# The sample value product in plain float32 on four 32-column tiles, and the attention loop written out for all eight pairs

## The chip, the cores and the metric

The kernel is one launch on one core of a Trainium2 chip. It is written engine by engine: TensorE (PE), VectorE (DVE), ScalarE (ACT), GpSimd (POOL) and SyncE (SP) each have their own instruction list, and semaphores order them against each other. The metric is device time in microseconds (us); lower is better. The kernel before took 1691.83 us, the median of three runs (1688.19 to 1693.17). About 0.3% (5 us) is what a measurement of this kernel can tell from no change.

## The reference, cut to what matters

One inference step of a decoder layer is computed for 256 prompt tokens and for 8 sample tokens (one token for each of 8 sequences, with 1024 past positions in 8 pages of 128 rows each). The stages are a joint input projection, forgetting attention for the prompt, forgetting attention for the samples over the paged cache, a causal depthwise convolution of width 31, a merge of the two branches, and a mixture of 32 experts. All data is float32. The part that the change touches is the last line of the sample attention:

```
k_past = cache_k[page_table].reshape(DB, past, N_HEADS, HEAD_DIM)
v_past = cache_v[page_table].reshape(DB, past, N_HEADS, HEAD_DIM)
...
p = softmax(q . k_all * scale + bias)            # 8 sequences, 16 heads, 1024 + 1 positions
return jnp.einsum('bhqk,bkhd->bqhd', p, v_all)   # the value product
```

For one sequence the value product takes the probabilities of 16 heads over 1025 positions and the values of 1025 positions by 1024 columns (16 heads of 64).

## The kernel before, in words

After the projections PE, DVE, ACT and POOL go through a loop of eight rounds. Round i handles two things that have nothing to do with each other: the prompt attention of head pair i (`head_pair`, heads 2i and 2i+1), and the sample value product of sequence i (`values`). DVE works on a third thing in the gaps, the depthwise convolution (`conv_rounds`: passes of `scalar_tensor_tensor` over 128 x 227 to 255 elements, lines L1259 and L1265, four rounds of six passes in each of the eight loop rounds). After eight loop rounds the stage is done; the merge projections (L555 again), the router and the experts follow, and none of them starts before it.

**The value product before.** PE multiplies in the 32-bit format F32R. The kernel does not rely on F32R to keep all bits, so each factor is split into a high and a low part, each stored as F32R. ACT rounds each page to its high part (`values_high`, L1003, 128x1024). The low part is page minus high part; POOL makes it for pages 0, 1, 3, 5 and 7 (`values_low`, L497) and DVE for pages 2, 4 and 6 (L1311). POOL also splits the probabilities (`probs_parts`, L486 to L490). PE then runs, for each page, high and low parts and two halves of 512 columns, one matmul with 32 output rows (16 high and 16 low heads, L644): 36 for a sequence with the new token. All 36 write the same 32 output rows of two PSUM banks:

```
lhs = p_parts[par][:, g, :]
parts = (v_hi[:, g % 4, :], v_lo[:, NPG * par + g, :])
...
last = mm(pb[5 + half][0:2 * H, :], lhs, v[:, half * 512:(half + 1) * 512],
          start=(g == 0 and k == 0), stop=(g == NPG and k == 1))
```

**The order in a round.** PE: the score matmuls of both heads (L670 to L674), pages 0 to 3, `turn_own_heads` for the sequence before (L658, 8 matmuls), pages 4 and 5, the transposes of the probabilities (L684), pages 6, 7 and the new token, and the prompt's value matmuls (L692, L693). DVE: the low part of page 2, mask and row maxima of both heads (L1317 to L1320), a convolution round, the reciprocals of the row sums (L1324), the low parts of pages 4 and 6 among three more convolution rounds, a copy of the turned heads (L1333), and the masking of the own heads (L1337) once the value product is done. ACT: exponentials (L1009), scaling (L911), copies, high parts and the staging of q, k, v and decay rows for the pair after next (`stage`). The loops run over registers (`Fori`), so each address is computed from a loop register, and q, k and v of a pair are first copied to a fixed place.

**Pages.** SP loads a value page into a ring buffer once the buffer is freed by PE's last matmul on it (`load_pages`, L278). The first weight chunk of the attention projection is loaded before the loop's pages, the other three after `v_mm` of the last sequence (L358 to L360). After the projections SP streams the expert weights (L364), each chunk into a place that PE's expert matmuls (L818, L837) have freed.

Of the kernel before, what the change touches and what calls it, by code (L numbers as in the profile page):

```python
# [6 lines left out]
F32R = mybir.dt.float32r  # L7
# [13 lines left out]
V_LOW_POOL = (0, 1, 3, 5, 7)  # L21
V_LOW_DVE = (2, 4, 6)
# [8 lines left out]
u_sig conv_done uout_turned uout_copied conv_stored p_parts_done prompt_read scores_mm row_stats  # L31
exps probs_done turned_mm probsT_copied oT_copied v_mm att_done v_hi_done v_low_pool v_low_dve
v_page_used pair_staged smp_out own_masked own_turned mean_mm centred squares var_mm var_done
# [9 lines left out]
def trunk_step(nc, x_prompt, x_sample, cache_k, cache_v, cache_logf, state_conv, page_table,  # L43
# [46 lines left out]
    with ExitStack() as ctx:  # L90
# [10 lines left out]
        places = {}  # L101

        def placed(name, shape):
            places[name] = nc.sbuf_base
            return sb(name, shape)

        def parts_at(name, shape, tensor, col):

            return nc.alloc_sbuf_tensor_at(name, shape, F32R, offset=-(-places[tensor] // 32) * 32 + 4 * col)

        ring = placed("ring", [P, 12, 2048])
        proj = placed("proj", [P, SEC * CH])
        xT = sb("xT", [P, KT, TOK])
        v_nat = placed("v_nat", [P, NT, D])
        S_smp = sb("S_smp", [P, NPG + 1, SH])
        lf = placed("lf", [P, NPG, SH])
        lf_after = placed("lf_after", [P, NPG, SH])
# [12 lines left out]
        small = placed("small", [P, 448])  # L130
        own_mask = sb("own_mask", [2 * H, H])
# [27 lines left out]
        q_st = [asc[:, 0:256], lf_cols[:, 0:256]]  # L159
        k_st = [asc[:, 256:512], lf_cols[:, 256:512]]  # L160
        v_st = [a.rearrange("p (t c) -> p t c", c=P) for a in (asc[:, 512:768], lf_cols[:, 512:768])]
        decay = [a.rearrange("p (h a c) -> p h a c", h=2, c=P) for a in (asc[:, 768:1536], la_cols[:, 0:768])]

        p_parts = [parts_at(f"p_parts{i}", [P, NPG, 2 * H], ("lf", "lf_after")[i], 768) for i in range(2)]
        p_new = parts_at("p_new", [P, 2, 2 * H], "small", 384)

        v_new = parts_at("v_new", [P, 2, D], "ring", 2048)
        v_hi = parts_at("v_hi", [P, 4, D], "ring", 2048 * 2)
        v_lo = parts_at("v_lo", [P, 16, D], "ring", 2048 * 4)
# [4 lines left out]
        own_heads = proj[0:2 * H, 2 * CH:2 * CH + D]  # L174
# [60 lines left out]


        K_USES, V_USES = NS, NS // 2

        def value_page(par, g):

            return ring[:, 4 + 4 * par + g // 2, (g % 2) * D:(g % 2 + 1) * D]

        def v_low_count(s, g):

            if g in V_LOW_DVE:
# [1367 lines left out]
```

## Time and profile before

| | |
|---|---|
| median of 3 runs | 1691.83 us (1688.19 to 1693.17) |
| the profiled execution, its own time | 1694.44 us |
| its span in the trace | 1692.7 us |
| PE busy | 1542.9 us (91%) |
| DVE busy | 746.8 us (44%) |
| ACT busy | 339.1 us (20%) |
| POOL busy | 204.4 us (12%) |
| DMA | 552.93 MB, mean 327 GB/s over the span |
| chain that ended last | PE 49%, SP's queue 16%, DMA 15%, DVE 10%, DVE's queue 7% |

The page's busy shares are means over stages with different limits. The loop of eight rounds lies between 280 and 506 us of the span; before it come the projections and the key products, after it the merge (to about 640 us) and the experts (to about 1675 us). In the trace a float32 matmul appears as two TensorE instructions, one F32R matmul as one. The granted clock is given as a share of 2.4 GHz: 1.00 is the upper level, 0.50 the lower (1.2 GHz), and a figure between is a stretch with both.

### The profile page before, as it was taken

The numbers are of one execution on the slowest core, as the hardware profiler recorded it, in microseconds if no ns is written. First come the engines' busy times: TensorE is split into PE (matmuls) and PEld (weight loads), VectorE is DVE, ScalarE is ACT, GpSimd is POOL, SyncE is SP. The second block draws the span as 40 slices with busy tenths as digits, with TensorE's granted clock in tenths as the row PEclk, the third lists the DMA queues.
The fourth block names the chain that finished last, engine by engine and source line by source line (L and its number), as shares of the span: only waits on it lengthen the run. The fifth ranks groups of instructions, "written<-read, shape, count | busy, mean of one in ns | idle before, by whom it ended". The sixth has DMA issues, their size and how long they took to land.

```text
span 1692.7 us, 22634 instructions
## 1 busy us (share of the span) xinstructions
PE 1542.9 (91%) x7136; PEld 750.9 (44%) x7136; DVE 746.8 (44%) x1423; ACT 339.1 (20%) x631; POOL 204.4 (12%) x135
## 2 busy tenths in 40 slices
PE   8998995788779978999999999999999999999995
PEld 6876783344338863333333333333333333333332
DVE  0598979898972142323232323223232232322325
ACT  1120115454523011111111111111111111111111
POOL 1345405454530000000000000000000000000000
PEclk9799997776868987999999999999999999999997
DMA  9699993344207724999999999999999999999992
GB/s 284 212 359 383 362 328 112 125 154 144 99 23 245 270 100 177 397 419 416 419 418 418 419 415 420 417 418 419 416 419 416 418 419 416 419 416 419 418 416 102
DMA packets 152590, 552.93 MB, mean 327 GB/s; under 512 B 21702, under 2 KB 63199, under 8 KB 117724
## 3 DMA queue, kind: packets, MB, share of 16 engines
q1 hardware_dynamic: 151262, 549.10, 82.9%
q10 hardware_dynamic: 1294, 3.42, 0.5%
q8 instruction: 16, 0.26, 0.1%
q14 instruction: 18, 0.15, 0.0%
HBM read 549.03 MB, written 4.40 MB: 327 GB/s over the span
## 4 chain that ended last, share of the span: by engine, by line
PE 49%; SPq 16%; DMA 15%; DVE 10%; DVEq 7%; issue 3%; ACT 1%; POOL 0%; ACTq 0%; POOLq 0%
PE pb L818 17%; SPq L364 14%; DMA ring<-in_w_gate_up 12%; PE pb L555 9%; PE pb L837 5%; DVEq L1164 3%; PE pb L783 3%; DVE proj L1265 3%; PE pb L801 3%; DVEq L1201 3%; DVE proj L1259 3%; PE pb L644 2%; DMA ring<-in_w_down 1%; PE pb L826 1%; DVE S_smp L1195 1%
## 5 line engine op out<-in xcount | busy, mean ns | idle before, releaser
L818 PE MATMUL pb<-ring,v_nat 128*64 128x512 f32 x2176 | 518.2, 603 | 13.5 <-DMA ring<-in_w_gate_up 12.0
L837 PE MATMUL pb<-ring,proj 128*64 128x512 f32 x1088 | 252.4, 602 | 16.2 <-DMA ring<-in_w_down 14.1
L818 PEld LDWEIGHTS pb<-ring,v_nat 128*64 128x64 f32 x2176 | 139.5, 137 | 273.5 <-issue 239.1
L555 PE MATMUL pb<-xT,ring 128*128 128x264 f32 x1024 | 236.9, 393 | 12.2 <-DMA ring<-in_w_in 11.9
L555 PEld LDWEIGHTS pb<-xT,ring 128*128 128x128 f32 x1024 | 197.5, 194 | 49.9 <-issue 12.3
L1491 DVE TENSOR_TENSOR proj<-pb,asc 128x256 f32<-128x256 f32 x136 | 48.1, 416 | 343.8 <-PE pb L826 343.8
L910 ACT COPY v_nat<-pb 128x512 f32<-128x512 f32 (+1 forms) x110 | 64.3, 587 | 587.4 <-PE pb L783 353.0
L837 PEld LDWEIGHTS pb<-ring,proj 128*64 128x64 f32 x1088 | 74.6, 138 | 188.2 <-issue 125.6
L1521 DVE TENSOR_TENSOR xT<-xT,pb 128x264 f32<-128x264 f32 x280 | 101.3, 423 | 69.5 <-PE pb L801 69.3
L910 ACT COPY proj<-pb 128x512 f32<-128x512 f32 (+3 forms) x96 | 43.6, 456 | 404.7 <-PE pb L555 217.9
L497 POOL TENSOR_TENSOR v_lo<-ring,v_hi 128x1024 fp32r<-128x1024 f32 x40 | 103.6, 2600 | 113.7 <-ACT v_hi L910 113.2
L1481 DVE COPY proj<-pb 128x512 f32<-128x512 f32 x34 | 23.5, 692 | 183.0 <-PE pb L818 183.0
L1259 DVE SCALAR_TENSOR_TENSOR proj<-proj,cw (+15 forms) x120 | 100.4, 840 | 2.5 <-issue 1.6
L783 PE MATMUL pb<-proj,v_nat 128*64 128x512 f32 x420 | 98.3, 604 | 0.8 <-DVE v_nat L1476 0.8
L644 PE MATMUL pb<-v_lo,p_parts 128*32 128x512 f32 x128 | 50.1, 480 | 51.8 <-DVE v_lo L1311 49.8
L472 POOL TENSOR_TENSOR ring<-ring 128x1024 f32<-128x1024 f32 x32 | 79.5, 2488 | 129.6 <-DMA ring<-q_scratch 52.6
L801 PE MATMUL pb<-lf,v_nat 64*128 64x264 f32 x560 | 82.5, 413 | 4.8 <-DVE xT L1521 3.9
L801 PEld LDWEIGHTS pb<-lf,v_nat 64*128 64x128 f32 x560 | 48.5, 187 | 64.0 <-DVE xT L1521 32.1
L1476 DVE TENSOR_SCALAR v_nat<-asc 128x64 f32 (+3 forms) x108 | 20.4, 246 | 123.7 <-PE pb L783 123.4
L1265 DVE SCALAR_TENSOR_TENSOR proj<-proj,cw 128x239 f32<-128x239 f32 (+13 forms) x112 | 74.3, 663 | 0.0
L910 ACT CAST v_hi<-ring 128x1024 fp32r<-128x1024 f32 x64 | 63.5, 1044 | 0.1
L1195 DVE TENSOR_REDUCE S_smp<-ring 128x1024 f32 x48 | 58.2, 1212 | 3.2 <-issue 3.2
(261 smaller groups left out, 1245.9 us busy)
## 6 DMA issues: line engine op xcount, KB each, us to landing
ring<-in_w_gate_up SPq DMA_DIRECT2D x272, 1024.0 KB, 20.1
ring<-in_w_down SPq DMA_DIRECT2D x136, 1024.0 KB, 23.9
ring<-in_cache_k SPq DMA_DIRECT2D x64, 512.0 KB, 6.3
ring<-in_cache_v SPq DMA_DIRECT2D x64, 512.0 KB, 4.7
ring<-in_w_in SPq DMA_DIRECT2D x28, 1024.0 KB, 8.9
ring<-q_scratch SPq DMA_DIRECT2D x8, 512.0 KB, 8.6
ring<-in_w_attn_proj SPq DMA_DIRECT2D x4, 1024.0 KB, 9.5
ring<-in_w_conv_proj SPq DMA_DIRECT2D x4, 1024.0 KB, 5.0
```

The source lines that it names most:

```text
L364: sp.dma_start(ring[:, place, :].rearrange("p (t n) -> p t n", t=2), src).then_inc(full[place], 16)
L497: nc.gpsimd.tensor_tensor(v_lo[:, NPG * par + g, :], value_page(par, g), v_hi[:, g % 4, :], ALU.subtract).then_inc(sem["v_low_pool"], 1)
L555: last = mm(pb[m % 2][:, 0:TOK], w[:, k, (m % 2) * P:(m % 2 + 1) * P], src[:, k, :], start=(k == 0), stop=(k == KT - 1))
L644: last = mm(pb[5 + half][0:2 * H, :], lhs, v[:, half * 512:(half + 1) * 512], start=(g == 0 and k == 0), stop=(g == NPG and k == 1))
L783: last = mm(pb[3][half * CAP:(half + 1) * CAP, :], sel[:, t, :], h_nat[:, t, half * 512:(half + 1) * 512], start=t == 0, stop=t == NT - 1)
L801: last = mm(pb[b][:, 0:TOK], out_sb[r, q * P:(q + 1) * P], selT[r, :], start=True, stop=True)
L818: last = mm(pb[b][half * CAP:(half + 1) * CAP, :], lhs, ring[:, place, c0:c0 + 512], start=c == 0, stop=c == KT - 1)
L837: last = mm(pb[2][half * CAP:(half + 1) * CAP, :], act_buf[:, 2 * k + t, :], ring[:, place + k, c0:c0 + 512], start=k == 0 and t == 0, sto ...
L910: return nc.scalar.copy(out, in_)
L1259: stt(acc, proj[:, bass.ds(u0, SEQ - d)], w_d, acc, ALU.mult, ALU.add)
L1265: stt(late[:, d:], proj[:, bass.ds(u0, n)], w_l, late[:, d:], ALU.mult, ALU.add)
L1521: tt(accT[:, k, :], accT[:, k, :], pb[b][:, 0:TOK], ALU.add)\
```

## The change

The value product is computed in plain float32. There are no high and low parts: ACT's rounding of pages, POOL's and DVE's subtractions and POOL's split of the probabilities are gone. Each page is used from the ring as it was loaded. Two pages with two halves each go to four column tiles of 32 output rows: page parity and half select the tile. The new token is one more row of a zero-padded 128-row page (`v_nat[:, 2, :]`) on the first two tiles. There are 18 float32 matmuls for a sequence. The window of `S_smp` that is loaded holds the 16 heads of two sequences, and a mask (`own_mask`) picks the rows of the own one.

The own heads are then [128, 512] instead of [32, 1024]: one DVE instruction on 128x512 replaces two on 32x512, four matmuls with two columns replace eight with one, and the turned heads of sequence i are copied one round later. The two parities of sequences alternate between PSUM banks 5 and 6. The loop is written out for all eight rounds on every engine and on SP, addresses are constants, and q, k and v of a pair are read in place; only the decay rows are still staged. SP loads the four chunks of the attention projection between the pages of sequences 2 to 5. POOL builds the masks and the zero page before its key products.

```
-V_LOW_POOL = (0, 1, 3, 5, 7)
-V_LOW_DVE = (2, 4, 6)
...
-            load_w(proj_w[0][:, :, 0:256], SEC, 0)
-            with sp.Fori(1, NS // 2) as i:
-                for par in range(2):
-                    for r in range(4):
-                        load_pages(vpages, i * 2 + par, r, 4 + 4 * par + r,
-                                   i + K_USES if par == 0 else i)
-            sp.wait_ge(sem["v_mm"], NS)
-            for c in range(1, 4):
-                load_w(proj_w[0][:, :, 256 * c:256 * (c + 1)], SEC, c)
+            for s in range(2, NS):
+                for r in range(4):
+                    load_pages(vpages, s, r, 4 + 4 * (s % 2) + r, s // 2 + (0 if s % 2 else K_USES))
+                if s < 6:
+                    load_w(proj_w[0][:, :, 256 * (s - 2):256 * (s - 1)], SEC, s - 2)
...
+            pool.wait_ge(sem["smp_products"], 1)
+            nc.gpsimd.memset(v_nat[:, 2, :], 0.0)
+            pool.drain().then_inc(sem["v_padded"], 1)
             with pool.Fori(0, NS // 2) as i:
                 for par in range(2):
                     key_products(i * 2 + par, par, i)
-
-
-            pool.wait_ge(sem["bias_mm"], 1)
-
-            def probs_parts(i, par):
...
-            def values_low(s, par, pages):
...
+            def values(s, rounds):
+
+                out, window = pb[5 + s % 2], slice(s // 2 * 2 * H, (s // 2 + 1) * 2 * H)
+                for r in rounds:
+                    if r == 0 and s >= 2:
+                        pe.wait_ge(sem["own_masked"], s - 1)
+                    if r < 4:
+                        buf = 4 + 4 * (s % 2) + r
+                        pe.wait_ge(full[buf], 32 * (s // 2 + 1) + (0 if s % 2 else 32 * K_USES))
+                    for g in (2 * r, 2 * r + 1):
                         for half in range(2):
...
+                            cols = slice(half * 512, (half + 1) * 512)
+                            q = 2 * (g % 2) + half
+                            if g <= NPG:
+                                v = v_nat[:, 2, cols] if g == NPG else \
+                                    ring[:, buf, (g % 2) * D + half * 512:(g % 2) * D + (half + 1) * 512]
+                                last = mm(out[32 * q:32 * q + 32, :], S_smp[:, g, window], v,
+                                          start=r == 0, stop=g >= NPG - 1)
+                    last.then_inc(free[buf] if r < 4 else sem["v_mm"], 1)
...
-            def head_pair(i, j):
-
-                par = j % 2
+            def head_pair(i):
+
+                par = i % 2
...
-                values(i, par, range(0, 4))
-                turn_own_heads(i)
-                values(i, par, range(4, 6))
+                values(i, range(0, 2))
+                if i:
+                    turn_own_heads(i - 1)
+                values(i, range(2, 3))
...
-                values(i, par, range(6, NPG + 1))
-                pe.wait_ge(sem["oT_copied"], i + 1)
+                values(i, range(3, 5))
+                if i:
+                    pe.wait_ge(sem["oT_copied"], i)
...
-            def values_high(s, par, n_par, pages, before=None):
...
-                    values_low(V_LOW_DVE[0])
...
+            for i in range(NS):
+                tile, j = i // 4 * 3 + 2, i % 4
...
+                conv_rounds(tile, 3, range(4 * j, 4 * j + 1))
+                dve.wait_ge(sem["exps"], i * 2 + 2)
+                v.reciprocal(psums, psums).then_inc(sem["row_stats"], 1)
+                conv_rounds(tile, 3, range(4 * j + 1, 4 * j + 4))
+                if j == 3:
+                    conv_end(tile, 3)
+                if i:
+                    keep_sample(i - 1)
+                dve.wait_ge(sem["v_mm"], i + 1)
+                tt(own_heads.rearrange("p (h d) -> p h d", d=HD),
+                   pb[5 + i % 2][:, :].rearrange("p (h d) -> p h d", d=HD),
+                   own_mask[:, i % 2, :].unsqueeze(2).to_broadcast([P, H // 2, HD]), ALU.mult)\
+                    .then_inc(sem["own_masked"], 1)
```

On PE, at the end of a round, before (a round with odd number; L644 is the value product, L692 and L693 are the prompt's value matmuls of first one head and then the other):

```order
L644 MATMUL pb<-v_lo,p_parts_50 32x512 [waits v_low_pool]
L644 MATMUL pb<-v_lo,p_parts_50 32x512
L644 MATMUL pb<-v_new,p_new 32x512 [waits v_hi_done]
L644 MATMUL pb<-v_new,p_new 32x512
L644 MATMUL pb<-v_new,p_new 32x512 [waits v_low_pool]
L644 MATMUL pb<-v_new,p_new 32x512
L692 MATMUL pb<-asc,lf 64x256 [waits probsT_copied,oT_copied]
L693 MATMUL pb<-asc,lf 64x128
L692 MATMUL pb<-asc,lf 64x256 [waits probsT_copied]
L693 MATMUL pb<-asc,lf 64x128
```

The same place of the changed kernel (L580 is the value product, L625 and L626 are the prompt's value matmuls):

```order
L580 MATMUL pb<-ring,S_smp 32x512 [waits full7]
L580 MATMUL pb<-ring,S_smp 32x512 x3
L580 MATMUL pb<-v_nat,S_smp 32x512 x2
L625 MATMUL pb<-asc,v_nat 64x256 [waits probsT_copied]
L626 MATMUL pb<-asc,v_nat 64x128
L625 MATMUL pb<-asc,v_nat 64x256 [waits probsT_copied]
L626 MATMUL pb<-asc,v_nat 64x128
```

The waits for the low and high parts are gone from PE's list; what is left there is the wait for the loaded page.

On DVE, from the end of one round to the start of the next, before (L1265 is the last convolution pass of the round, L1333 the copy of the turned heads, L1337 the masking, L1311 the low part of a page, L1317 to L1320 mask and row maxima):

```order
L1265 SCALAR_TENSOR_TENSOR proj<-proj,cw 128x233
L1332 REGISTER_ALU
L1333 ISA [waits own_turned]
L1333 COPY o_smp<-pb 128x8
L1337 TENSOR_TENSOR proj<-pb,own_mask 32x512 [waits v_mm]
L1337 TENSOR_TENSOR proj<-pb,own_mask 32x512
L1310 ISA
L1311 TENSOR_TENSOR v_lo<-ring,v_hi 128x1024 [waits v_hi_done]
L1316 ISA
L1317 TENSOR_TENSOR asc<-pb,cmask 128x384 [waits scores_mm]
L1319 TENSOR_REDUCE small<-asc 128x1
L1320 TENSOR_REDUCE small<-asc 128x1
```

The same place of the changed kernel (L1162 the last convolution pass, L1201 the copy, L1222 the masking, L1208 to L1211 mask and row maxima):

```order
L1162 SCALAR_TENSOR_TENSOR proj<-proj,cw 128x233
L1201 COPY o_smp<-pb 128x4x2 [waits own_turned]
L1222 TENSOR_TENSOR proj<-pb,own_mask 128x512 [waits v_mm]
L1208 TENSOR_TENSOR asc<-pb,cmask 128x384 [waits scores_mm]
L1210 TENSOR_REDUCE small<-asc 128x1
L1211 TENSOR_REDUCE small<-asc 128x1
```

One low part stood between the masking and the next round's scores (two more stand inside the round, and five on POOL); in the changed kernel none is left on either engine, and the register and address instructions (ISA, REGISTER_ALU) of the loop are gone too.

## Rows read from the trace of the kernel before

**Rows 1.** Stages: us, PE, PEld, DVE, ACT, POOL busy (count), clock, DMA share, GB/s.
```profile
280.57:505.97 225.40, 173.57 (x671) 90.96 (x670) 198.83 (x302) 109.23 (x234) 104.66 (x62) 0.73 0.34 113
930.00:1660.00 730.00, 698.68 (x3367) 243.81 (x3363) 209.75 (x569) 107.81 (x171) 0.00 (x0) 1.00 1.02 417
```

**Rows 2.** Chain of waits in one round: start us, us, what.
```profile
323.94 1.24 DVE v_lo L1311
325.22 4.61 PE pb L644 x10
```

**Rows 3.** Waits, 280 to 506 us: total us, times, longest.
```profile
PE pb L644 <- DVE v_lo L1311: 49.8, 8, 8.1
```

**Rows 4.** Timeline of POOL and DVE: start us, us, engine, line, what.
```profile
285.96 2.47 POOL L497 TENSOR_TENSOR v_lo<-ring,v_hi 128x1024 fp32r<-128x1024 f32 x1 [8.17 <-ACT v_hi L910]
286.10 2.60 DVE L1259 SCALAR_TENSOR_TENSOR proj<-proj,cw  x1
```

**Rows 5.** Timeline of DVE with POOL idle, start us, us.
```profile
325.08 0.47 DVE L1259 SCALAR_TENSOR_TENSOR proj<-proj,cw  x1
...
327.65 0.48 DVE L1259 SCALAR_TENSOR_TENSOR proj<-proj,cw  x1 [0.20 <-issue]
```

**Rows 6.** Timeline of POOL's first key product, and of DVE at the loop's start.
```profile
58.28 4.64 POOL L472 TENSOR_TENSOR ring<-ring 128x1024 f32<-128x1024 f32 x2 [52.62 <-DMA ring<-q_scratch]
...
264.93 2.40 DVE L1259 SCALAR_TENSOR_TENSOR proj<-proj,cw 128x242 f32<-128x242 f32 x1
...
280.57 0.55 DVE L1317 TENSOR_TENSOR asc<-pb,cmask 128x384 f32<-128x384 f32 x1
...
282.89 0.41 DVE L1255 TENSOR_SCALAR proj<-proj,cw,cpar  x1
```

**Rows 7.** Timeline of DVE and PE at the loop's end.
```profile
504.70 1.27 DVE L1337 TENSOR_TENSOR proj<-pb,own_mask 32x512 f32<-32x512 f32 x2
...
513.85 6.86 PE L714 MATMUL pb<-proj,ones_after 128*128 128x264 f32 x16
```

**Rows 8.** Timeline of PE at the upper clock.
```profile
302.31 0.66 PE L692 MATMUL pb<-asc 128*64 128x256 f32 x4
302.79 0.27 PE L693 MATMUL pb<-asc 128*64 128x128 f32 x1
...
303.11 0.49 PE L670 MATMUL pb<-lf 64*128 64x128 f32 x2
...
307.46 0.81 PE L644 MATMUL pb<-v_hi,p_parts 128*32 128x512 f32 x2
...
491.42 1.94 PE L658 MATMUL pb<-ones_after,proj 32*128 32x1 f32 x16
...
495.17 0.82 PE L684 MATMUL pb<-ident,asc 128*128 128x128 f32 x6
```

**Rows 9.** Timeline of PE at the lower clock.
```profile
329.75 1.13 PE L692 MATMUL pb<-asc,lf 128*64 128x256 f32 x4
...
331.24 0.79 PE L670 MATMUL pb<-asc 64*128 64x128 f32 x2
...
339.10 1.42 PE L644 MATMUL pb<-v_hi,p_parts 128*32 128x512 f32 x2
```

**Rows 10.** Timeline of PE: float32, 512 columns, the whole array.
```profile
233.95 1.02 PE L612 MATMUL pb<-lf,ones_after 128*128 128x512 f32 x2
...
234.81 1.02 PE L613 MATMUL pb<-lf_after,ones_after 128*128 128x512 f32 x2
```

**Rows 11.** Chain: float32, 512 columns, two 64-column tiles.
```profile
692.01 3.43 PE pb L818 x16
```

**Rows 12.** Stretches of 2 us, columns as in rows 1.
```profile
322.00:324.00 2.00, 0.00 (x0) 0.00 (x0) 1.85 (x3) 0.00 (x0) 1.14 (x1) 0.51 0.01 4
...
342.00:344.00 2.00, 2.00 (x9) 0.97 (x8) 1.93 (x6) 2.00 (x3) 0.08 (x1) 0.87 0.00 0
```

**Rows 13.** Waits of SP's queue, 500 to 1000 us, as in rows 3.
```profile
SPq L364 <- PE pb L818: 174.1, 68, 44.9
```

More of the change, by code:

```diff
@@ L6 @@
 F32 = mybir.dt.float32
-F32R = mybir.dt.float32r
 I32 = mybir.dt.int32
@@ L473, in key_products @@
                                             qb[par], ALU.mult).then_inc(sem["prodP_full"], 1)
+            for par in range(2):
+                first, second, third, fourth = (
+                    ident[:, 32 * a + 16 * par + 8 * (a % 2):32 * a + 16 * par + 8 * (a % 2) + 8] for a in range(4))
+                nc.gpsimd.tensor_tensor(own_mask[:, par, :], first, second, ALU.add)
+                fence()
+                nc.gpsimd.tensor_tensor(own_mask[:, par, :], own_mask[:, par, :], third, ALU.add)
+                fence()
+                nc.gpsimd.tensor_tensor(own_mask[:, par, :], own_mask[:, par, :], fourth, ALU.add)
+            nc.gpsimd.memset(half_rows[:, :], 0.0)
+            for a in range(4):
+                fence()
+                nc.gpsimd.memset(half_rows[32 * a:32 * a + 32, a % 2:a % 2 + 1], 1.0)
+            fence()
+            pool.wait_ge(sem["smp_products"], 1)
+            nc.gpsimd.memset(v_nat[:, 2, :], 0.0)
+            pool.drain().then_inc(sem["v_padded"], 1)
             with pool.Fori(0, NS // 2) as i:
@@ L653, in turn_own_heads @@
             def turn_own_heads(s):
                 pe.wait_ge(sem["own_masked"], s + 1)
[L656 to L658 removed]
+                if s:
+                    pe.wait_ge(sem["smp_out"], s)
+                for j in range(4):
+                    last = mm(pb[7][:, 2 * j:2 * j + 2], own_heads[:, j * P:(j + 1) * P], half_rows[:, :],
@@ L989, in _, with softmax_pair @@
             store_section(6, tiles=range(6, 8))
-            def values_high(s, par, n_par, pages, before=None):
-                for g in pages:
-                    buf = 4 + 4 * par + g // 2
-                    if g % 2 == 0:
-                        act.wait_ge(full[buf], n_par * 32 + (32 * K_USES + 32 if par == 0 else 32))
-                    act.wait_ge(sem["v_page_used"], s * NPG + (g + 1))
-                    if g >= 4 or before is not None:
-                        of, old = (s, g - 4) if g >= 4 else (before, g + 4)
-                        name, count = v_low_count(of, old)
-                        act.wait_ge(sem[name], count)
-                    copy(v_hi[:, g % 4, :], value_page(par, g)).then_inc(sem["v_hi_done"], 1)
-            def softmax_pair(i, par, n_par, staging=True, ahead=True):
+            def softmax_pair(i):
                 for hh in range(2):
```

221 lines of the change are left out of this document (49 added, 172 removed).

## The prediction

> **What bounds the kernel now.** I read the stages first, then the chain of waits inside the loop of eight rounds, the waits there, and at last single instructions on the timeline. The loop runs from the first mask on DVE at 280.57 us [rows 6] to the end of the last masking, 504.70 + 1.27 = 505.97 us [rows 7]. That is 225.4 us, 28.2 us a round. In it DVE is busy 198.83 us and PE 173.57 us, and POOL works 104.66 us [rows 1]. In the chain a round goes from convolution passes to DVE's low part of a page (1.24 us) and from there to PE's last ten value matmuls (4.61 us) [rows 2]. PE waits 49.8 us in the loop for DVE's low parts, once in each round [rows 3]. So DVE sets the end of a round, PE finishes it, and the next round's scores come behind.
>
> DVE is slow for a reason that the timeline shows. While POOL runs a subtraction of 2.47 us, a convolution pass that starts beside it takes 2.60 us [rows 4]. With POOL idle the same pass is in flight for 0.47 us, and a whole round of six passes with its fence goes from 325.08 to 327.65 us, 2.57 us [rows 5]. One POOL instruction stretches one DVE pass about sixfold, and POOL has five of them in each round.
>
> The experts' stage is bound by the weights that it reads: DMA share 1.02 from 930 to 1660 us [rows 1]. Its stream starts when PE releases places: SP waits there 174.1 us for PE's expert matmuls [rows 13]. So an earlier start of the experts moves everything behind it.
>
> **The change, part by part.** I work against the profiled execution, 1694.44 us, which is 2.6 us above the median of the runs.
>
> *DVE's round.* Out go three low parts a round and all of POOL's subtractions, so no pass is stretched. What is left: mask and maxima of two heads, 280.57 to 282.89, 2.3 us [rows 6]; four convolution rounds of 2.57 us [rows 5], 10.3 us; reciprocals and one small copy, two instructions at most as long as a pass, together 0.5 us [rows 5]; the masking, one instruction with 512 columns where two took 1.27 us [rows 7], 0.65 us. The sum is 13.8 us. Twice in the loop a tile group of the convolution ends, six short adds; I put each at 2.0 us, under a round of six passes. Eight rounds: 8 x 13.8 + 4 = 114 us instead of 225.4, 111 us less, if nothing else becomes the bound.
>
> *PE's round.* At the upper clock: scores from 303.11 to 307.46, 4.35 us; prompt values from 302.31 to 303.11, 0.8 us; transposes 0.82 us; turned heads with half of the 16 passes that took 1.94 us, 1.0 us [rows 8]. The value product is new. A float32 matmul is two passes, and one pass of 512 columns on the whole array takes (234.81 - 233.95) / 2 = 0.43 us [rows 10]. Nothing in the trace runs float32 on four tiles. From above it costs 36 passes one behind the other, 15.5 us; from below all four tiles run at once, and the two busiest have 5 matmuls, 10 passes, 4.3 us. The nearest row is the expert matmul on two 64-column tiles: 16 passes in 3.43 us, 0.21 us each, exactly half of the whole-array pass [rows 11]. Two tiles overlap fully, so I take full overlap of four, 4.3 us, and keep 15.5 for the range. PE's round is then 4.35 + 0.8 + 0.8 + 1.0 + 4.3 = 11.3 us, under DVE's 13.8. At the lower clock the scores take 7.9 us (331.24 to 339.10) and the prompt values 1.5 us (329.75 to 331.24) [rows 9]; doubled, the rest is 1.6 + 1.9 + 8.6, and the round is 21.4 us, over DVE's.
>
> *The clock.* PE's granted clock is 0.73 over the loop [rows 1], about half of the time at either level. It fell to 0.50 after PE had been idle, and at 342 to 344 us, after PE had been busy again from 325.22 us on, it came back [rows 2, 12]. In the changed loop PE idles some 2 us in a round of 13.8 at the upper level and not at all at the lower. With half of the time at each level a round takes 2 / (1/13.8 + 1/21.4) = 16.8 us if every slow stretch delays DVE, and 14.8 us by PE's work alone (11.3 and 21.4). I take 15.3, nearer to the lower end, because the long waits that PE has now (up to 8.1 us [rows 3]) are gone. That costs 8 x 1.5 = 12 us of the 111.
>
> *The start and the end of the loop.* Between 264.93 and 276 us four DVE instructions of about 2.4 us stand beside POOL's first subtractions, of which the first is shown [rows 6]; each falls to about 0.4. With the low part of 1.24 us [rows 2] that stood ahead of the first mask, the loop starts some 9 us earlier. At the end PE needed 7.9 us from the last masking to the mean of the convolution (505.97 to 513.85 [rows 7]), because its last value matmuls came late. In the changed order the last product is done while DVE still convolves; behind the masking only 8 turned-head passes remain, 1.9 us at the lower clock. That is 6 us.
>
> *What costs nothing.* POOL's masks and zero page stand before its key products, where POOL is idle for 52.62 us [rows 6]. ACT loses its roundings, which were no bound. Written-out code drops register work on DVE, which the passes hid. Pages: the DMA share of 0.34 over 225.4 us [rows 1] is 77 us of transfers; three more chunks add under 10 us, and 87 us in a loop of 126 us leaves room. Without that cover a round could not be under 87/8 = 11 us, still below the others. The new wait of ACT for the zero page stands far behind POOL's memset.
>
> *Sum.* 111 - 12 + 9 + 6 = 114 us: 1694.4 - 114 = 1580 in a profiled execution, 1578 us for the median.
>
> **The rivals.**
>
> *The clock stays at the lower level* for the whole loop. For: the stretch from 322 to 342 us [rows 12]. Against: PE would then work without a gap, and it is in such stretches that the level rose before. 21.4 us a round cost 61 us of the 126: 1694.4 - 65 - 2.6 = 1627 us.
>
> *Matmuls start in order across tiles.* If a matmul's second pass must wait for its first on the same tile, and the next tile's first pass may not start ahead of it, only two passes are ever in flight, and a value matmul costs 0.43 us however many tiles there are: 18 x 0.43 = 7.7 us, a round of 14.7 us at the upper and 28.2 us at the lower clock. With half of the time at each, 19.3 us: 44 us lost, 1610 us. Against: in the program the second head's L692 stands behind the first head's L693, and yet all four passes of L692 begin before the first L693, at 302.31 and 302.79 us [rows 8]; different column tiles don't wait for each other there. The Trainium skill, in "TensorE: Matmul & The Clock Gate" (Part 3, The mechanism), says of matmuls on tiles that they are "pc-monotone in start AND end", which is this rival; those rows do not agree with it.
>
> *No overlap of four tiles.* 36 passes in a row make PE's round 22.5 us at the upper clock: 126 - 70 = 56 us gained, 1636 us. At the lower clock it is 31 + 12.8 = 43.8 us, and the loop is 240 us longer than with 13.8: 1694.4 - 126 + 240 - 2.6 = 1806 us, slower than before. The place is the value product on PE; it decides from 13.8 + 126/8 = 29.5 us a round. For it: no row shows four float32 tiles. Against: rows 11, and dense work has raised the clock.
>
> *The gain doesn't reach the end.* If the weight stream ended when it ends now, the time would stay at 1692 us. Against: SP's waits for PE [rows 13].
>
> **How the numbers follow.** My forecast, rounds of 13.8 to 17.5 us, 1560 to 1600 us: 71%. Lower clock throughout, 1600 to 1628: 12%. In order across tiles, 1610: 8%. No overlap at the upper clock, 1636: 4%; at the lower, slower: 4%. No gain: 1%. The range is 1559 to 1628 us. It takes in the first three cases but for some 10 in 100 at their edges, and leaves out the last three. About 0.3% (5 us) is what can be told from no change: faster by more 94%, within 2%, slower 4%.
>
> **What would show it.** In the changed profile DVE's passes should take about 0.47 us throughout the loop, and no POOL instruction should stand in it. Rounds, read from mask to mask, should be 13.8 us where the clock is 1.00 and up to 21 where it is 0.50. The value product should take about 0.11 us a pass at the upper clock; 0.21 would be the order across tiles, 0.43 no overlap. The stages from the mean on should be as long as now. A loop of over 160 us would make the forecast wrong, and so would experts that wait longer for weights than now.

## The result, and the profile after

The changed kernel takes 1554.24 us (median of 4 runs, 1550.53 to 1558.36), the kernel before 1692.5 us beside it: a ratio of 0.919, 95% interval 0.916 to 0.922. The forecast was 1578 us with a range from 1559 to 1628. The direction is right, the gain is larger than forecast, and the time lies 5 us below the range. The two profiled executions are 1694.44 and 1552.75 us, so 141.7 us are to be explained where 114 were forecast.

The loop and the experts' stage in the profile after, with the columns of [rows 1] (us, busy time and count of PE, PEld, DVE, ACT and POOL, clock, DMA share, GB/s):

```profile
267.83:374.13 106.30, 98.79 (x618) 46.30 (x618) 98.97 (x270) 49.73 (x159) 2.70 (x5) 0.96 0.74 278
930.00:1540.00 610.00, 575.58 (x2775) 201.90 (x2771) 176.87 (x475) 89.06 (x142) 0.00 (x0) 0.99 0.98 402
```

The loop went from 225.4 to 106.3 us, 13.3 us a round. PE and DVE are each busy for 93% of it. POOL, 104.66 us before, does next to nothing. The clock is 0.96 where it was 0.73.

DVE and PE where the loop begins and where it ends, on the timeline after (start us, us, engine, line, what; [rows 5 to 7] answer to them):

```profile
265.82 2.10 DVE L1195 TENSOR_REDUCE small<-S_smp 128x128 f32<-128x1152 f32 x1
267.83 0.56 DVE L1208 TENSOR_TENSOR asc<-pb,cmask 128x384 f32<-128x384 f32 x1
...
274.87 0.48 DVE L1156 SCALAR_TENSOR_TENSOR proj<-proj,cw 128x254 f32<-128x254 f32 x1
...
277.34 0.48 DVE L1156 SCALAR_TENSOR_TENSOR proj<-proj,cw 128x253 f32<-128x253 f32 x1
...
279.81 0.69 DVE L1222 TENSOR_TENSOR proj<-pb,own_mask 128x512 f32<-128x512 f32 x1
...
373.45 0.68 DVE L1222 TENSOR_TENSOR proj<-pb,own_mask 128x512 f32<-128x512 f32 x1
...
375.10 3.81 PE L648 MATMUL pb<-proj,ones_after 128*128 128x264 f32 x16
```

The first mask starts at 267.83 instead of 280.57, 12.7 us earlier. A convolution round of six passes takes 2.47 us (274.87 to 277.34), close to the 2.57 us that it took before with POOL idle [rows 5]. Behind the last masking (374.13) the mean follows after 1.0 us instead of 7.9, and takes 3.81 us instead of 6.86 [rows 7]. So the 141.7 us are: the loop 119.1, its earlier start 12.7, its end 6.9, the mean 3.1, together 141.8. Everything behind the mean is as long as it was. SP's queue still waits for PE's expert matmuls, 172.5 us from 375 to 930 us where it was 174.1 [rows 13]:

```profile
SPq L325 <- PE pb L752: 172.5, 67, 45.1
```

One round of PE on the timeline after, where before the long waits of [rows 3] stood (start us, us, engine, line, what; in brackets the idle time before it and what ended it):

```profile
323.01 1.92 PE L580 MATMUL pb<-ring,S_smp 128*32 128x512 f32 x16
324.87 1.05 PE L590 MATMUL pb<-half_rows,proj 128*128 128x2 f32 x8
325.85 1.07 PE L580 MATMUL pb<-ring,S_smp 128*32 128x512 f32 x8
327.24 1.24 PE L616 MATMUL pb<-ident,asc 128*128 128x128 f32 x6 [0.33 <-ACT asc L845]
328.41 1.07 PE L580 MATMUL pb<-ring,S_smp 128*32 128x512 f32 x8
329.30 1.03 PE L580 MATMUL pb<-v_nat,S_smp 128*32 128x512 f32 x4
330.25 0.66 PE L625 MATMUL pb<-asc,v_nat 128*64 128x256 f32 x4
...
331.06 0.48 PE L603 MATMUL pb<-proj 64*128 64x128 f32 x2
...
335.68 0.64 PE L580 MATMUL pb<-ring,S_smp 128*32 128x512 f32 x4
```

From one round's first value pass to the next, 323.01 to 335.68, PE is idle for 0.33 us. This round of 12.67 us is a short one; its neighbours take 13.2 us. The value passes of pages cost 0.11 us each on average: 16 take 1.86 us (323.01 to 324.87), 8 take 0.89. They start in groups of four, one on each tile, and a group takes 0.43 to 0.47 us. The passes of the new row, which fill two tiles, take 0.24 us each. The scores go from 331.06 to 335.68. PE no longer waits for DVE's low parts; its one wait in the loop is for the probabilities that ACT scales (total us, times, longest):

```profile
PE pb L616 <- ACT asc L845: 5.5, 7, 0.9
```

The clock at the start of the loop and in the rest of it, columns as above:

```profile
268.00:272.00 4.00, 4.00 (x20) 1.29 (x23) 3.67 (x12) 1.97 (x8) 0.00 (x0) 0.50 0.00 0
272.00:276.00 4.00, 4.00 (x28) 1.22 (x22) 3.85 (x11) 2.35 (x6) 0.00 (x0) 0.83 0.66 220
276.00:280.00 4.00, 4.00 (x24) 2.21 (x20) 3.85 (x11) 2.13 (x7) 0.00 (x0) 1.00 0.86 328
280.00:374.00 94.00, 86.49 (x554) 41.40 (x552) 87.30 (x238) 43.14 (x138) 2.57 (x5) 0.98 0.77 291
```

The loop begins at the lower level (1.2 GHz), rises within its first round and stays at the upper one: 0.98 over the last seven rounds. I had forecast half of the time at each level.

### The profile page after: what moved, and what is told of

It is laid out like the page before. It is cut to its first block, busy times and chain, and to the rows that moved or that the text cites. A ratio compares the mean times of both kernels' runs of the same rounds, so it can differ in the third digit from the quotient of the medians.

```text
span 1550.3 us, 21492 instructions
## 1 busy us (share of the span) xinstructions
PE 1451.7 (94%) x7056; PEld 695.3 (45%) x7056; DVE 638.0 (41%) x1389; ACT 271.7 (18%) x542; POOL 89.2 (6%) x73
## 4 chain that ended last, share of the span: by engine, by line
PE 41%; SPq 27%; DMA 16%; DVE 6%; DVEq 5%; issue 3%; ACT 1%; POOL 0%; ACTq 0%; POOLq 0%
SPq L325 25%; PE pb L752 13%; DMA ring<-in_w_gate_up 13%; PE pb L494 10%; PE pb L771 5%; DVEq L1099 3%; PE pb L717 2%; DVEq L1065 2%; PE pb L735 2%; DMA ring<-in_w_down 1%; PE pb L760 1%; PE pb L580 1%; DVE proj L1156 1%; DVE S_smp L1093 1%; DVE proj L1162 1%
## 5 line engine op out<-in xcount | busy, mean ns | idle before, releaser
L494 PE MATMUL pb<-proj,ring 128*128 128x264 f32 x256 | 57.4, 386 | 1.0 <-DVE proj L1267 1.0
L717 PEld LDWEIGHTS pb<-proj,v_nat 128*64 128x64 f32 x420 | 30.4, 139 | 61.7 <-issue 60.8
L1156 DVE SCALAR_TENSOR_TENSOR proj<-proj,cw 128x255 f32<-128x255 f32 (+14 forms) x120 | 56.0, 470 | 2.1
L494 PEld LDWEIGHTS pb<-proj,ring 128*128 128x128 f32 x256 | 48.5, 190 | 9.6 <-DVE proj L1267 1.4
L1162 DVE SCALAR_TENSOR_TENSOR proj<-proj,cw 128x239 f32<-128x239 f32 (+13 forms) x112 | 50.8, 454 | 0.0
```

The lines of the kernel that those rows point to most:

```text
L494: last = mm(pb[m % 2][:, 0:TOK], w[:, k, (m % 2) * P:(m % 2 + 1) * P], src[:, k, :], start=(k == 0), stop=(k == KT - 1))
L717: last = mm(pb[3][half * CAP:(half + 1) * CAP, :], sel[:, t, :], h_nat[:, t, half * 512:(half + 1) * 512], start=t == 0, stop=t == NT - 1)
L1156: stt(acc, proj[:, bass.ds(u0, SEQ - d)], w_d, acc, ALU.mult, ALU.add)
L1162: stt(late[:, d:], proj[:, bass.ds(u0, n)], w_l, late[:, d:], ALU.mult, ALU.add)
```

## The experiments

My theory before the runs: POOL's stretching of DVE's passes was the loop, and with it gone the clock stays up too. The rivals: the value product by itself, the written-out code, the earlier weights, or DVE alone as the bound. The kernel before took 1700 to 1702 us beside the experiments (1692.5 above), so a run is compared by its ratio, or in its trace from the first mask to the start of the mean of the convolution. That stretch is 233.3 us before and 107.3 after; the changed kernel profiled once more (e9_after) has 105.4, so 2 us there tell nothing by themselves, and the first mask, too, varies by 2 us among runs that do the same ahead of it:

| run | ratio to before | 95% interval | first mask, us | mean starts, us | between, us | clock there |
|---|---|---|---|---|---|---|
| before | 1 | | 280.6 | 513.8 | 233.3 | 0.73 |
| after | 0.919 | 0.916 to 0.922 | 267.8 | 375.1 | 107.3 | 0.96 |
| e2_before_no_pool_low | 0.940 | 0.937 to 0.943 | 272.5 | 413.6 | 141.1 | 0.99 |
| e1_pool_busy | 0.958 | 0.955 to 0.961 | 280.2 | 450.4 | 170.2 | 0.78 |
| e3_before_written_out | 0.997 | 0.996 to 0.999 | 277.9 | 515.6 | 237.7 | 0.70 |
| e5_few_values | 0.922 | 0.918 to 0.925 | 269.9 | 389.6 | 119.7 | 0.79 |
| e6_one_tile | 0.945 | 0.941 to 0.949 | 268.4 | 425.9 | 157.5 | 0.99 |
| e7_late_weights | 0.914 | 0.910 to 0.917 | 269.5 | 376.8 | 107.3 | 0.96 |
| e8_row_tiles | 0.915 | 0.912 to 0.918 | 268.0 | 377.4 | 109.4 | 0.88 |
| e4_conv_less | 0.915 | 0.911 to 0.919 | 268.3 | 373.8 | 105.5 | 0.98 |
| e9_after | 0.915 | 0.913 to 0.918 | 268.6 | 374.0 | 105.4 | 0.98 |
| e10_order | 0.914 | 0.911 to 0.917 | 268.3 | 371.2 | 102.9 | 0.98 |
| e11_act_mask | 0.913 | 0.911 to 0.916 | 270.3 | 371.5 | 101.2 | 0.98 |
| e12_act_mask_rows | 0.913 | 0.911 to 0.916 | 270.1 | 371.1 | 101.0 | 0.96 |

**POOL taken out of the kernel before.** The edit:

```diff
-                    nc.gpsimd.tensor_tensor(v_lo[:, NPG * par + g, :], value_page(par, g), v_hi[:, g % 4, :],
-                                            ALU.subtract).then_inc(sem["v_low_pool"], 1)
+                    pool.sem_inc(sem["v_low_pool"], 1)
...
-                        parts = (v_hi[:, g % 4, :], v_lo[:, NPG * par + g, :])
+                        parts = (v_hi[:, g % 4, :], v_hi[:, g % 4, :] if g in V_LOW_POOL else v_lo[:, NPG * par + g, :])
...
```

> The kernel before with POOL's five subtractions of low parts per sequence left out (the low product of those pages is taken of the rounded page a second time, so PE has as many matmuls as before); ACT's rounding, DVE's three subtractions and the high and low products stay. Port theory: DVE's passes fall from 0.84 and 0.66 us to about 0.47 and 0.45 and its three subtractions to about 1.1 us, a round goes from 28 to about 18 us (2.3 + 10.3 + 3.3 + 1.5 of DVE), the loop from 225 to about 145, the time to about 1612 us. Rival (PE with its high and low products and its lower clock bounds the loop): PE's round of 21 us at the lower clock keeps the loop at 170 or more, and the time above 1635 us. Second rival (POOL has no part in it): within 5 us of 1692.

Measured: the mean starts at 413.6 instead of 513.8, 100 us of the 139 that the change brought up to that place, with every matmul and rounding of the value product still there. Two stretches of this run, columns as above:

```profile
307.00:325.00 18.00, 17.16 (x91) 9.84 (x90) 16.98 (x39) 15.19 (x35) 2.47 (x5) 1.00 0.69 234
325.00:343.00 18.00, 17.26 (x90) 9.79 (x89) 16.32 (x41) 15.31 (x35) 1.41 (x6) 1.00 0.68 234
```

DVE is busy nearly throughout rounds of 17.5 us (passes of 0.47 us, low parts of 1.23), as the port theory said. From the first mask to the end of the last masking the loop takes 139 us where the theory had 145; the rest of the 100 us is an earlier first mask (8 us) and a mean that follows the last masking 6 us sooner. The clock is 1.00 in these rounds, with the old value product on PE. The rival with PE as the bound (170 us or more in the loop) falls: its 21 us a round were a PE at the lower clock. The edit also frees PE from waiting for POOL's low parts themselves, but that wait was 2.0 us in the whole loop before, where the wait for DVE's low parts was 49.8 [rows 3].

The other 38 us, from this run to the changed kernel, no run takes apart. DVE's work alone would account for them: three low parts of 1.23 us and a masking of two instructions instead of one are 4.3 us a round, and a round is 4.2 us longer than in the changed kernel. That is an estimate, and not shown.

**POOL put back into the changed kernel.** The edit:

```diff
+            pool.wait_ge(sem["bias_mm"], 1)
+            for i in range(NS):
+                pool.wait_ge(sem["scores_mm"], i * 2 + 1)
+                for g in range(5):
+                    nc.gpsimd.tensor_tensor(lf_cols, proj[:, 0:D], proj[:, D:2 * D], ALU.subtract)
+                    fence()
...
```

> The changed kernel with five subtractions of 128x1024 on POOL in each of the eight rounds, into a buffer that nothing reads in the loop; nothing else is changed, so the value product stays as it is. Port theory (the two engines stretch each other, and taking POOL out of the loop is what shortened DVE's round): beside 12.4 us of POOL (5 x 2.47) DVE finishes some 5 passes at about 2.5 us, and the rest of its 12.5 us of work (about 10 us) follows undisturbed, so a round goes from 13.2 to about 22.5 us, the loop from 106 to about 180, the time to about 1630 us; and since PE then waits some 10 us in each round, its clock falls as it did in the loop before. Rival (the shorter round comes from the value product alone, and POOL's passes run beside DVE without a price): the loop stays at 106 us and the time within 5 us of 1554.

Measured: the mean starts 75 us later than in the changed kernel, 12.4 us of it ahead of the first mask, where the first of POOL's eight groups of five stands (265.65 to 278.02). POOL and DVE in one round on the timeline, columns as above:

```profile
339.00 12.31 POOL L459 TENSOR_TENSOR lf<-proj 128x1024 f32<-128x1024 f32 x5 [11.02 <-PE pb L615]
...
341.26 0.56 DVE L1217 TENSOR_TENSOR asc<-pb,cmask 128x384 f32<-128x384 f32 x1 [1.07 <-PE pb L615]
...
344.05 2.55 DVE L1171 SCALAR_TENSOR_TENSOR proj<-proj,cw 128x228 f32<-128x228 f32 x1
346.52 2.57 DVE L1165 SCALAR_TENSOR_TENSOR proj<-proj,cw 128x244 f32<-128x244 f32 x1
349.01 2.54 DVE L1171 SCALAR_TENSOR_TENSOR proj<-proj,cw 128x228 f32<-128x228 f32 x1
351.48 0.46 DVE L1165 SCALAR_TENSOR_TENSOR proj<-proj,cw 128x244 f32<-128x244 f32 x1
```

Beside POOL a convolution pass takes as long as POOL's instruction; the pass behind the last of them takes 0.46 us again. DVE's mask, which has one input in PSUM, keeps its 0.56 us. The Trainium skill, "SBUF — State Buffer" (Who interferes with whom), says that a DVE instruction with two SBUF inputs contends with a GpSimd instruction that reads SBUF; these rows agree: the passes are stretched, and the mask, with one of its two inputs in SBUF, is not. From this round's first mask to the next round's (338.95 to 360.91) it is 22.0 us, close to the forecast of 22.5. The price is not only in DVE's time: the reciprocals that ACT needs to scale the probabilities stand behind the first convolution round, which POOL stretches, and PE waits 59.8 us in the loop for those probabilities, up to 12.2 us at once. The clock is 0.76 in the stretch from 301 to 322 us:

```profile
301.00:322.00 21.00, 14.42 (x78) 6.44 (x78) 18.29 (x33) 6.55 (x21) 10.05 (x5) 0.76 0.67 236
```

So the low clock goes with POOL's work: taking that work out of the old kernel raised the clock, and putting it into the new one lowered it. The rival (no price) falls.

**The loops of the kernel before written out.** Only the loop heads change, on PE, DVE, ACT and POOL:

```diff
-            with pe.Fori(0, NS // 4) as i_four:
+            for i_four in range(NS // 4):
...
```

> The kernel before with only the loops over the sequences written out for all pairs on PE, DVE, ACT and POOL; its high and low parts and staging copies stay. Theory (writing out is worth nothing, since the engines wait for DVE's passes and not for the issue of instructions): within 4 us of 1692. Rival (address arithmetic and branches of the rolled loops were in the rounds of 28 us): at 0.5 to 1 us a round, 4 to 8 us faster; if the code of the longer program has to be fetched while the engines wait, as many slower.

Measured: 1696.95 against 1702.17 us, a ratio of 0.997, so 5 us faster (1 to 8 by the interval); in the trace 4.4 us more between first mask and mean, after a first mask 2.7 us earlier. The theory's 4 us and the rival's 4 to 8 both lie in the interval, and the run does not part them; at most 0.5% of the time is in it, of the 8% to be explained.

**The weights of the projection loaded late.**

```diff
-                if s < 6:
-                    load_w(proj_w[0][:, :, 256 * (s - 2):256 * (s - 1)], SEC, s - 2)
+            sp.wait_ge(sem["v_mm"], NS)
+            for c in range(1, 4):
+                load_w(proj_w[0][:, :, 256 * c:256 * (c + 1)], SEC, c)
```

> The changed kernel with the weights of the attention projection loaded as in the kernel before: one chunk ahead of the pages of the third sequence, the other three after the last value product. Theory (moving the loads is worth nothing: the mean and the first chunk stand ahead of the others, and the sum of the gain, 138.8 us up to the mean and 3.1 in it, closes without them): within 3 us of 1554. Rival (3 MB less are to be moved after the loop, where the queue is busy with weights): 3 MB at about 400 GB/s, so some 8 us slower.

Measured: 1553.13 us, where the changed kernel takes 1553.97 us in e9_after (ratios 0.914 and 0.915). The earlier loads are worth nothing that can be told; the rival's 8 us slower are excluded.

**All pages but two on one column tile.**

```diff
-                            q = 2 * (g % 2) + half
+                            q = 2 * (g % 2) + half if g >= 6 else 0
...
```

> The changed kernel with all value products of pages 0 to 5 on the first of the four column tiles (24 of 36 matmuls per round; their four sums run into one and the result of the samples is wrong for it); as many matmuls, the same pages. Theory (four tiles run beside each other: a pass starts each 0.11 us, and on one tile it takes 0.43 us): 48 passes take 20.5 us instead of 5.2, a PE round of 12.2 becomes 27.5 us, the loop some 118 us longer, the time about 1672 us, at the upper clock, since PE never waits. Rival (PE is not in the round's way, or the passes of one tile overlap too): within 10 us of 1554.

Measured: the mean starts at 425.9 us, 50.8 us later, and the time is 1604.9 us. The rival (within 10 us of 1554) falls. The chain in this run:

```profile
329.94 5.58 PE pb L580 x13
335.51 0.98 PE pb L590 x8
336.50 3.55 PE pb L580 x8
...
340.85 1.84 PE pb L580 x12
```

Eight passes on one tile take 3.55 us, 0.44 each; the twelve of pages 6, 7 and of the new row on their own tiles take 1.84, about what they take in the changed kernel (328.41 to 330.25 above). The mechanism is as expected, the size was mine to get wrong: a sequence has 18 value matmuls and 36 passes, and I had taken 36 matmuls. The 24 passes of the six pages go from 2.6 to 10.3 us, 7.7 more; with the 1 us that PE had waited that is 6.7 us a round or 54 in all, against 50.8 measured. In e5_few_values the text has the same slip (12 of 18 matmuls are left out, 24 passes); its 2.6 us stand.

**Less work on PE.** Pages 0 to 5 left out of the value product:

```diff
-                            if g <= NPG:
+                            if g == 6 or g == 7 or g == NPG:
...
```

> The changed kernel with the value products of pages 0 to 5 of each sequence left out (24 of 36 matmuls per round; pages 6, 7 and the new row stay), so that PE has about 2.6 us less in a round of 13.2 and waits that much more; the pages are still loaded. It tells what holds the round and what the clock does when PE has less to do. DVE theory (DVE's 12.5 us of work bounds the round, PE only just fits beside it): the loop keeps its 106 us or loses at most 3 us, if the clock stays at its upper level. PE theory (the chain runs through PE's 12.2 us): the round falls by 2 us or more, the time by 16 us or more. Clock theory (the term that I had taken from the loop before: the lower level about half of the time as soon as PE waits): PE's remaining 9.6 us become 14 at half of the time low, so the loop gets 10 us or more longer although work was taken out.

Measured: with 2.6 us a round taken off PE, the mean starts 14.5 us later, 2.1 of it ahead of the first mask. The stretch from the first mask on, and PE's waits from 296 to 374 us:

```profile
269.90:389.60 119.70, 87.57 (x435) 47.41 (x435) 100.18 (x271) 50.84 (x160) 3.31 (x6) 0.79 0.67 239
```

```profile
PE pb L619 <- ACT asc L848: 19.0, 5, 3.9
```

PE has 30% fewer matmuls, waits up to 3.9 us for the probabilities, and its granted clock falls to 0.79. The PE theory falls. The DVE theory was given for a clock that stays up, and this one did not. The clock theory, 10 us or more, holds with 12.4 us between first mask and mean.

**Score products of two heads in turn.**

```diff
+                for hh, (s0, s1, r) in enumerate(sc):
+                    mm(s0, qT[r, i, 0:P], kT[r, i, 0:P], start=True, stop=False)
+                for hh, (s0, s1, r) in enumerate(sc):
+                    mm(s0, decay[par][:, hh, 0, :], after, start=False, stop=True)
...
```

> The changed kernel with the score products of the two heads of a pair issued in turn, so that those with 64 rows of the upper and of the lower half of the array can run beside each other; nothing else is changed. If they overlap, PE has 0.64 us less in a round (two passes of 0.107 and two of 0.215), if not, as much as before. DVE theory (DVE's 12.5 us of work and 0.7 us between its instructions bound the round): within 3 us of 1554, or up to 5 us slower, as the first head's scores come later and PE waits more, which can cost clock as in the run with few value products. PE theory (the chain runs through PE): about 5 us faster.

Measured: the products do overlap. The scores of one round on the timeline of this run, and PE's waits in its loop:

```profile
332.15 0.49 PE L603 MATMUL pb<-proj 64*128 64x128 f32 x4
332.57 0.71 PE L605 MATMUL pb<-ones_after,lf_after 128*128 128x128 f32 x4
333.21 0.70 PE L607 MATMUL pb<-proj 64*128 64x256 f32 x4
...
335.35 1.92 PE L580 MATMUL pb<-ring,S_smp 128*32 128x512 f32 x16
```

```profile
PE pb L619 <- ACT asc L848: 12.5, 7, 4.8
```

Four passes of L603 take 0.42 us (332.15 to 332.57), where in the changed kernel two do. The scores of a round take 3.20 us instead of 4.62, a saving of 1.42 where 0.64 was expected; the overlap of the 64-row products is 1.05 of it (0.42 in L603, 0.63 in L607), the rest lies in the products on the whole array. Yet the stretch to the mean is 109.4 us, 2 to 4 us more than in the changed kernel, and the clock is 0.88 in it. Both heads' scores now end close together, PE waits 12.5 us for the probabilities where it waited 5.5, and what was saved in work is lost in the waits and the clock. The ratio is 0.915, that of e9_after, so the PE theory (5 us faster) falls.

**Less work on DVE.** One of four convolution steps left out:

```diff
-                conv_rounds(tile, 3, range(4 * j + 1, 4 * j + 4))
+                conv_rounds(tile, 3, range(4 * j + 1, 4 * j + 3))
```

> The changed kernel with one of the four steps of the convolution left out in each round (3 to 6 passes, about 2.6 us of DVE's 12.5). DVE theory alone (DVE bounds the round, PE has room): the round follows down to 10.6 us, 21 us off the loop. Balanced theory (PE's 12.2 us of work and about 1 us of waits stand right behind DVE): the round goes no lower than about 12.4 us, so 3 to 8 us off the loop. PE theory: nothing changes, within 3 us.

Measured: three rounds of this run, columns as above:

```profile
309.00:348.00 39.00, 36.51 (x241) 17.52 (x237) 31.21 (x88) 19.49 (x63) 0.00 (x0) 1.00 1.03 394
```

The changed kernel in e9_after, the same stretch:

```profile
309.00:348.00 39.00, 36.50 (x238) 17.61 (x234) 36.94 (x103) 19.33 (x63) 0.00 (x0) 1.00 1.02 389
```

DVE has 5.7 us less to do in 39 us, and PE does the same in the same time. The stretch to the mean is 105.5 us, that of e9_after 105.4. The DVE theory, 21 us off the loop, falls, and so does the balanced theory with its 3 to 8 us; the PE theory's "nothing changes" is what came. PE with its wait bounds the round, and DVE's 12.3 us fit beside it. The step left out stands behind the reciprocals. The first step of a round stands ahead of them, and so in the way of the probabilities that PE waits for; no run moved it.

**A version that cuts both.** e9_after is the changed kernel once more. e10_order moves two pages ahead of the wait for the probabilities:

```diff
-                values(i, range(2, 3))
+                values(i, range(2, 4))
...
-                values(i, range(3, 5))
+                values(i, range(4, 5))
```

> The changed kernel unaltered, beside the three that follow, so that differences of a few us can be read within one call. Every theory: the same time as before, 1550 to 1558 us.

> The changed kernel with the fourth pair of value pages moved ahead of the wait for the first head's probabilities, so that PE has 0.85 us more to do before that wait (0.7 us a round in the trace of the changed kernel) and as much less behind it. PE theory (PE's 12.2 us and its waits bound the round): 0.4 to 0.7 us a round, so 3 to 5 us faster. DVE theory (DVE's 12.5 us and 0.7 us between its instructions stand right behind): within 2 us.

e11_act_mask has that order, and the mask of the value result on ACT; e12_act_mask_rows has the score products in turn besides:

```diff
+            def mask_own(s):
+                act.wait_ge(sem["v_mm"], s + 1)
+                for h in range(H // 2):
+                    last = copy(own_heads[:, HD * h:HD * (h + 1)], pb[5 + s % 2][:, HD * h:HD * (h + 1)],
+                                own_mask[:, s % 2, h:h + 1])
+                last.then_inc(sem["own_masked"], 1)
...
```

> The same order, and the mask of the value result (0.68 us of DVE in each round) and the copy of the turned column (0.17 us) on ACT, one round later, as eight scaled copies of 64 columns; ACT is busy 6.2 us of 13.2. Balanced theory (PE and DVE are both within 1 us of the round, so that only cutting both shortens it): DVE has 11.7 us of work and 0.7 between it, PE 12.2, a round of 12.5 to 12.7, so 4 to 6 us faster than the changed kernel. Rival (ACT's 2 us more come late for the copy of the head pair's output or for the next exponentials, and PE waits for them): no gain or up to 5 us slower.

> The kernel of the run before this one with the two heads' score products issued in turn, which took 1.1 us of PE's work out of a round in the run with row tiles alone. Work theory (less work on PE is less time, now that DVE and the wait are cut): 12.4 us a round, bounded by DVE, 6 us or more faster than the changed kernel. Clock theory (as in the runs with few value products and with row tiles, PE waits more and gives the gain back by its lower clock): no faster than the run before this one, or slower.

Measured beside each other: 1553.97, 1552.04, 1552.21 and 1550.54 us, with ratios from 0.915 to 0.913 whose intervals (each 0.003 to either side) overlap. In the traces the stretch to the mean falls from 105.4 to 102.9, 101.2 and 101.0 us. That has the sign of the PE theory for e10_order (2.5 us, where it gave 3 to 5) and of the balanced theory for e11_act_mask (4.2, where it gave 4 to 6), but 2 us of it tell nothing, and the mean itself starts no earlier in e11_act_mask (371.5) than in e10_order (371.2). In the time, 2 to 3.5 us of 1554 cannot be told from nothing. In e11_act_mask PE waits once for 0.4 us in the 62 us from 296 to 358, where it waits 3.8 us in e9_after. The score products in turn bring nothing on top of that, and here it is not the clock that takes the gain back. The same 62 us in e11_act_mask and then in e12_act_mask_rows, columns as above:

```profile
296.00:358.00 62.00, 61.03 (x398) 29.52 (x394) 58.78 (x159) 39.09 (x147) 0.00 (x0) 1.00 0.90 346
296.00:358.00 62.00, 55.82 (x410) 27.21 (x402) 59.21 (x163) 39.50 (x148) 0.00 (x0) 1.00 0.86 330
```

The clock is 1.00 in both. PE has 5.2 us less to do and waits 5.5 us for the probabilities, while DVE is busy for 59.2 of the 62 us: with PE's work and wait cut, DVE is the next bound, as the work theory had it. Its 6 us (3.4 measured) did not come, and the clock theory's "no faster than the run before this one" came for another reason than the clock. None of the three is shown to beat the changed kernel.

## Why the prediction was too careful

*DVE's round* held in its mechanism and was oversized. No pass is stretched (0.47 us), and four convolution rounds and the rest take 12.4 us of work where 13.8 was added up. A round is 13.3 us, and eight of them are 106.3 us where 114 were forecast. That DVE would bind it did not hold: DVE and PE came out within a microsecond of each other, and e4_conv_less shows that PE, with its wait for the probabilities, was the later of the two.

*The four tiles* held: 0.11 us a pass, and 0.44 on one tile. PE's round of 11.3 us was undersized by 1 us: the round shown has 12.3 us of work (scores 4.62 instead of 4.35, value passes 4.8 instead of 4.3, transposes 1.17 instead of 0.82).

*The clock* is the step that failed, and the largest miss in the sum: 12 us of the 111 were taken off for a round at the lower level half of the time, and the loop after its first round ran at 0.98. I had the share of the two levels from the loop before, and that was the wrong place to read it. There the low clock was an effect of the stretched DVE passes: e2_before_no_pool_low has the old value product and a clock of 0.99, e1_pool_busy has the new one and 0.78. The same cause stood in the sum twice, once as the gain of 111 us and once as a loss that would remain. The worry itself had a ground: with 2.6 us less work a round PE's clock fell to 0.79 and the loop lost 12 us (e5_few_values). With 1.4 us less, in e8_row_tiles, it was 0.88. PE in fact had 1 us more work in a round than I had added up, so some of the high clock may be luck; what it would have been with my 11.3 us no run shows.

*The start* came out at 12.7 us where 9 were forecast. Of these, 10.1 lie between the same convolution pass of 243 elements and the first mask (264.02 to 280.57 before, 261.34 to 267.83 after): the four stretched passes and the low part, nearly as forecast. The other 2.7 stand ahead of that pass, and their cause stays open; e3_before_written_out, with POOL's subtractions in it, reaches the pass at 261.53 too. *The end* held (6.9 for 6). *The mean* was missed: 16 matmuls take 3.81 instead of 6.86 us (a median of 0.39 us each instead of 0.65), 3 us that follow from the clock again.

In the sum: 119.1 instead of 111 - 12 = 99 for the loop, 12.7 for 9, 6.9 for 6, 3.1 for 0. Of the 28 us missing, 12 are the clock term, 8 the rounds, 4 the start, 3 the mean, 1 the end. The range left out the time because its low end was the forecast without a loss of clock, 1566 us, less a little; rounds shorter than 13.8 us and a mean at the upper clock were not in it.

*What costs nothing*: the earlier weights cost nothing (e7_late_weights), and PE never waits for a page in the loop, though the DMA share is 1.02 in its middle. POOL's masks, the zero page and ACT's roundings no run takes one by one. *The rivals*: the lower clock throughout, the order across tiles and the two cases of less overlap were given 28% together, and none of them came. The order across tiles would have been 0.21 us a pass, and the rows show 0.11. The Trainium skill, in "TensorE: Matmul & The Clock Gate" (Part 3, The mechanism), has matmuls on tiles start and end in program order; these passes do not agree with it.

## What to carry to other kernels

Price a stretch between engines together with all that waits on it: here the stretched DVE passes made PE wait, the clock was low with these waits, and the low clock made PE look like the next bound, so that 100 of 139 us hung on five instructions a round of an engine that the chain hardly named. A clock read in a loop belongs to that loop's waits, and is not carried over to a loop without them. Where two engines are within a microsecond of each other, taking work off one brought nothing, and taking work off TensorE alone lengthened the loop. Cutting both and filling the wait took some 4 us off a stretch of 105 in the trace, and in the time even that was too little to show.

## What the runs showed of the hardware

- Four float32 value products on four 32-column tiles overlap in full: 0.11 us a pass of 512 columns on average, 0.44 us where they share one tile.
- Two score products with 64 rows each, on the upper and the lower half of the array, overlap in full when they are issued in turn: four passes of 128 columns in 0.42 us, and the two of one head alone take 0.42 too.
- Less work on TensorE made a loop longer: 12 of 18 value matmuls a round left out, and the stretch to the mean went from 107.3 to 119.7 us at a granted clock of 0.79 instead of 0.96.
- Beside POOL's subtractions DVE's passes with two inputs in SBUF went from 0.46 to 2.55 us; its mask with one input in PSUM kept 0.56 us. The clock went with it: without the subtractions 0.99 instead of 0.73 in the old kernel, with them 0.78 instead of 0.96 in the new one.
